# Far tokens' x and B kept on chip in a hybrid SSD and attention layer: one tile of channels a round is convolved, turned, weighed and multiplied into the scan state

## The chip, the cores and the metric

The kernel runs on the 8 cores of one Trainium2 chip. Each core has TensorE (PE, matrix products), VectorE (DVE), ScalarE (ACT), GpSimd (POOL) and SyncE (SP, which issues DMAs), its on-chip memory SBUF, and the accumulators PSUM that TensorE writes. The metric is the device time of one execution in microseconds, that of the slowest core. Every core computes 256 of the 2048 latent tokens; nothing is exchanged between cores, so each core projects all 2304 tokens (256 of context, 2048 latent) for what its own tokens need from the others.

## The reference, cut to what matters

```python
p_l = h_l @ w_in                      # h: modulated RMSNorm, (2048, 1024)
...
xbc = jax.nn.silu(dwconv_centred(xbc_raw, conv_w, conv_b))     # 5 taps along the tokens
xs, bm, cm = x (16 heads x 64), B (2 groups x 128), C (2 groups x 128)
dt = jax.nn.softplus(dt_raw + dt_bias)                         # per direction and head
...
# ssd_scan, one direction, in chunks of 128 tokens
X = xs * dt
chunk_states = jnp.einsum("bcsgn,bgrcs,bcsgrp->bcgrpn", bc, decay_to_end, X)
state = state * dec + st              # over the chunks
y = y_diag + y_off                    # inside the chunk, and from the state that enters it
...
y_s = rms_norm(y_ssd * silu(z), ssd_norm_g)
out = concat([attention * silu(g_attn), y_s]) @ w_out
new = x + gate * out
```

For a core's own 256 tokens the scan needs all other tokens only through the two states that enter from the left and from the right. A far token's part in them is its x, weighed by dt and by its decay up to the own tokens, times its B: an outer product of B (128 states) with x (64 values a head). The decays depend on dt alone and are known early.

## The kernel before, in words

The kernel is a row of stages with a barrier between them: `stage_front` (norm, k, v and dt of all tokens), `stage_columns` (all other columns of the input projection, and the convolution), `stage_ssd` (the scan), `stage_attention`, `stage_out`. Each stage has a block of code for every engine, and an engine runs its own list strictly in the order in which it is written; engines wait for each other by semaphores. The order is the author's, with no scheduler.

**The column stage, `stage_columns` (line 720).** The products are exact to nearly fp32 by splitting both factors in a high and a low half: `channel_products` (711) makes three matmuls for each of 8 slices of the model width, 24 in all, into one PSUM bank. The low half of the activations is there already; each 128 columns of weights are loaded (`load_w`, 836, 512 KB), ScalarE makes the high half (`high_w`, 989) and GpSimd the low half (`low_w`, 1124). There are 10 rounds, one for each tile of 128 channels of x (8) and B (2). In a round TensorE computes the tile over all 2304 tokens (five blocks, 256 and four of 512, each with its own bank), and then 1 to 7 of the 26 *small jobs* that concern only the 256 own tokens (24 matmuls of 256 columns): C, the attention gate, z and q. After every job a `pe.drain()` tells that its weights are free. ScalarE copies the five blocks into `cells`, GpSimd puts the edges in, VectorE runs the five taps of the convolution over all 2336 columns (`conv`, 1178), ScalarE applies Silu and stores the tile to DRAM as `xb_t` (`store_y`, 1068). A q job has a chain of its own over ScalarE, VectorE and TensorE: take, transpose, square, sum, root, rotate, transpose back, split, store (`take_q`, `turn_in`, `square_q`, `total_q`, `root_q`, `rotate_q`, `turn_q`, `high_q`, `low_q`); from one round to the next one q runs through it.

**The scan stage, `stage_ssd` (1352).** SyncE loads blocks of 256 tokens of x and B back (`load_block`, 1435, ten times; two buffers). TensorE transposes each 128 tokens to rows (`turn`, 1507, ten transposes), VectorE weighs x (`weigh`, 1685), ScalarE copies B, TensorE multiplies B with the weighed x for the 128 tokens (`outer`, 1523), and VectorE adds each block's sum to the two states with a factor of 0 or 1 that tells on which side the block lies (`add`, 1696). Between these in the same lists stands the own chunk: matrices of decays (`ow_sums`, broadcasts of the cumulated steps, four DMAs), masks, the products inside the chunk, the row of the output gate (`add_gate`, 1746). At the end come the products of the state with C (`add_off`, 1778) and the gating with z.

## Time and profile before

| | us |
|---|---|
| Median of 3 runs | 1046.19 (1044.27 to 1049.48) |
| The profiled execution | 1046.07 |
| Its span on the slowest core (core 2) | 1044.3 |
| Spans of the 8 cores | 1022.8 to 1044.3 |
| PE busy | 872.6 (84%) |
| DVE busy | 684.2 (66%) |
| POOL busy | 411.1 (39%) |
| ACT busy | 352.0 (34%) |
| L1188 on DVE, the taps of the convolution, x40 | 165.9 |
| L714 and L715 on PE, products of the rounds, x400 each | 151.9 and 150.1 |
| DMA of x and B back, ow_xb, x10 | 1280 KB each |

The column stage lies at about 229 to 591 us, the scan stage at 594 to 742. Busy times are sums over the whole span; matmuls overlap, so that TensorE's busy time is more than what its work needs. A duration in a row is that of one instruction or, where rows are merged, from the start of the first to the end of the last, and what stands in brackets is the idle time before it and what ended it. "issue" is a wait for nothing that the profile shows.

### The profile page before, as it was taken

The page shows a single profiled execution, that of the slowest core. Times are in us where ns is not written, and L with a number is a line of the kernel's source. Part 1 is how long each engine was busy: PE and PEld are TensorE (multiplying, and loading weights), DVE is VectorE, ACT ScalarE, POOL GpSimd, SP SyncE. Part 2 cuts the span into 40 slices and gives each one's busy share as a digit, 9 for nine tenths or more (in the row PEclk, how much of TensorE's full clock was granted, in tenths as well). Part 3 has the DMA queues.
Part 4 walks back from the last instruction along what each step waited for, and adds up shares of the span by engine and source line. Part 5 has one row for each costly group of instructions (what it writes and reads, how often), then busy time and mean ns, then how long its engine had stood idle before and what let it go on. Part 6 is the DMA issues. An engine that isn't in the chain of part 4 may idle for free. (4 is left out here: it accounts for less than half of the span.)

```text
span 1044.3 us, 11629 instructions; the slowest of 8 cores (1022.8 to 1044.3 us)
## 1 busy us (share of the span) xinstructions
PE 872.6 (84%) x4389; PEld 640.5 (61%) x4389; DVE 684.2 (66%) x726; ACT 352.0 (34%) x596; POOL 411.1 (39%) x255
## 2 busy tenths in 40 slices
PE   4957979959989999999999474678479999999597
PEld 2356878958878888888888452435334334344285
DVE  1378999542664676556775453898386777767683
ACT  3344353332233333433334210110114444445351
POOL 1317474002442544223442404641306555557440
PEclk9877777868999999999999887789559999989899
DMA  8764111132252334423244478850593544000110
GB/s 258 232 208 136 54 50 59 60 87 66 72 137 60 107 77 121 118 67 104 77 120 126 130 215 225 242 171 1 109 228 103 126 150 117 20 11 6 33 49 40
DMA packets 123746, 114.10 MB, mean 109 GB/s; under 512 B 7305, under 2 KB 110633, under 8 KB 122923
## 3 DMA queue, kind: packets, MB, share of 16 engines
q1 hardware_dynamic: 106827, 96.06, 33.1%
q10 hardware_dynamic: 16864, 17.30, 4.9%
q8 instruction: 35, 0.57, 0.2%
q14 instruction: 20, 0.16, 0.1%
HBM read 88.93 MB, written 24.42 MB: 109 GB/s over the span
## 5 line engine op out<-in xcount | busy, mean ns | idle before, releaser
L1188 DVE SCALAR_TENSOR_TENSOR cm_y<-cm_cells,cols,cm_y 128x2336 f32<-128x2336 f32 x40 | 165.9, 4148 | 1.4
L714 PE MATMUL cm_acc<-h_hi,cm_w_hi 128*128 128x512 f32 (+1 forms) x400 | 151.9, 380 | 12.4 <-DVE first_lo L85 6.9
L715 PE MATMUL cm_acc<-h_lo,cm_w_hi 128*128 128x512 f32 (+1 forms) x400 | 150.1, 375 | 0.0
L2268 DVE TENSOR_REDUCE at_top<-at_ps_max 128x2 f32<-128x1024 f32 (+1 forms) x80 | 85.5, 1113 | 57.9 <-PE at_ps_max L2135 57.4
L2224 ACT ACTIVATE at_prob<-at_ps_s 128x512 f32<-128x512 f32 x144 | 80.5, 596 | 113.7 <-PE at_ps_s L2115 112.3
L1129 POOL TENSOR_TENSOR cm_w_lo<-cm_w_raw,cm_w_hi 128x1024 fp32r<-128x1024 f32 x27 | 99.3, 3677 | 23.9 <-ACT cm_w_hi L997 22.3
L2071 POOL TENSOR_TENSOR at_sum_pool<-at_sum_pool,at_prob 128x1024 f32<-128x1024 f32 x32 | 77.4, 2418 | 70.1 <-ACT at_prob L2224 68.8
L716 PE MATMUL cm_acc<-h_hi,cm_w_lo 128*128 128x512 f32 (+1 forms) x280 | 103.8, 371 | 0.0
L714 PEld LDWEIGHTS cm_acc<-h_hi,cm_w_hi 128*128 128x128 f32 x400 | 77.8, 194 | 26.5 <-DVE first_lo L85 7.3
L715 PEld LDWEIGHTS cm_acc<-h_lo,cm_w_hi 128*128 128x128 f32 x400 | 78.0, 195 | 12.0
L2162 PE MATMUL at_ps_o<-at_prob,at_v 128*64 128x512 f32 x288 | 81.4, 647 | 0.0
L1151 POOL TENSOR_TENSOR cm_cells<-cm_cells,cm_halo 128x14 f32<-128x14 f32 (+1 forms) x40 | 7.6, 223 | 173.9 <-ACT cm_cells L1004 173.9
L714 PE MATMUL cm_small<-h_hi,cm_w_hi 128*128 128x256 f32 (+1 forms) x208 | 61.0, 293 | 10.3 <-issue 6.0
L2115 PE MATMUL at_ps_s<-at_q,at_k_hi 128*128 128x512 f32 x144 | 67.5, 469 | 0.0
L2115 PEld LDWEIGHTS at_ps_s<-at_q,at_k_hi 128*128 128x128 f32 x144 | 28.5, 198 | 56.6 <-ACT at_prob L2224 37.8
L1517 PE MATMUL ow_ps_x<-ident,ow_xb 128*128 128x128 f32 x160 | 27.0, 324 | 43.2 <-DMA ow_xb<-xb_t 29.1
L531 POOL TENSOR_TENSOR x_low<-x_low,fr_rstd 128x512 f32<-128x512 f32 (+1 forms) x30 | 39.5, 1348 | 52.8 <-DVE fr_rstd L596 52.8
L2135 PE MATMUL at_ps_max<-at_k_hi,at_q 64*128 64x512 f32 (+1 forms) x80 | 36.2, 517 | 28.0 <-DVE at_top L2268 16.3
L2115 PE MATMUL at_ps_s<-at_q_shift,at_k_lo 128*128 128x512 f32 x144 | 59.2, 411 | 0.0
L356 PE MATMUL fr_k_acc<-fr_wk_hi,h_hi 128*128 128x256 f32 x144 | 49.7, 345 | 11.3 <-ACT fr_raw L482 9.1
L715 PE MATMUL cm_small<-h_lo,cm_w_hi 128*128 128x256 f32 (+1 forms) x208 | 59.0, 283 | 0.0
L716 PEld LDWEIGHTS cm_acc<-h_hi,cm_w_lo 128*128 128x128 f32 x280 | 53.5, 191 | 8.9
(270 smaller groups left out, 2077.7 us busy)
## 6 DMA issues: line engine op xcount, KB each, us to landing
cm_w_raw<-in_w_in_dram SPq DMA_DIRECT2D x27, 512.0 KB, 4.7
ow_xb<-xb_t SPq DMA_DIRECT2D x10, 1280.0 KB, 12.3
xb_t<-cm_y ACTq DMA_DIRECT2D x10, 1152.0 KB, 5.0
staging<-in_ada_w_dram SPq DMA_DIRECT2D x4, 2048.0 KB, 24.2
x_low<-in_x_t_dram SPq DMA_DIRECT2D x4, 2048.0 KB, 21.9
ou_early_raw<-in_w_out_dram SPq DMA_DIRECT2D x16, 512.0 KB, 7.3
first_w<-in_w_in_dram SPq DMA_DIRECT2D x9, 512.0 KB, 4.6
at_k_hi<-k_t SPq DMA_DIRECT2D x8, 576.0 KB, 9.9
```

What stands on the lines that cost most here:

```text
L356: pe.matmul(to, h_hi[:, k, tok], hi[:, k], start=(k == 0), stop=False)
L531: pool.tensor_tensor(x_part(g, k), x_part(g, k), rstd[:, g % 2, 0:BLOCKS[g][1]], ALU.mult).then_inc(x_scaled_pool, 1)
L714: pe.matmul(bank, w_hi[:, k], h_hi[:, k, tok:tok + width], start=(k == 0), stop=False)
L715: pe.matmul(bank, w_hi[:, k], h_lo[:, k, tok:tok + width], start=False, stop=False)
L716: last = pe.matmul(bank, w_lo[:, k], h_hi[:, k, tok:tok + width], start=False, stop=(k == KD - 1))
L1129: pool.tensor_tensor(w_lo[i % W_RING], w_raw[i % W_RING], w_hi[:, i % HI_RING].bitcast(F32), ALU.subtract).then_inc(w_split, 1)
L1188: dve.scalar_tensor_tensor(out, src[:, k:k + width], tap, out, ALU.mult, ALU.add).then_inc(done, 1)
L2071: pool.tensor_tensor(sum_pool[:], left, pair_of(st.m, q).rearrange("p t c -> p (t c)"), ALU.add).then_inc(pool_added, 1)
L2115: last = pe.matmul(bank, k[:, u * P:(u + 1) * P], x.rearrange("p r t -> p (r t)"), start=first, stop=not first)
L2162: last = pe.matmul(ps_o[odd * ODD:odd * ODD + HEAD_DIM, :], v[:, first + odd, g * HEAD_DIM:(g + 1) * HEAD_DIM], pair_of(m, first // 2)[:, ...
L2224: act.activation(pair_of(st.m, u // 2)[:, u % 2], ps_s[:, (u % 2) * HEADS_Q:(u % 2 + 1) * HEADS_Q], ACT.Exp).then_inc(exp_done, 1)
L2268: dve.tensor_reduce(top[:, r:r + 2, x:x + 1], pair, AX.X, ALU.max).then_inc(chunk_top, 1)
```

## The change

The column stage now has ten rounds of the channel tiles first, in the order B0, x0 to x3, B1, x4 to x7, and all 26 small jobs after them. The store to DRAM and `load_block` go. While TensorE computes round r, the tile of round r-1 is finished on chip: VectorE convolves it in two halves, ScalarE applies Silu, TensorE transposes its 18 pieces of 128 tokens in five groups (`turn_group`), VectorE weighs x from PSUM (`weigh`), ScalarE keeps B as rows (`take_b`), and TensorE multiplies B with the weighed x (`multiply`), one 128x128 product for each piece and, for the context, for each direction, into a PSUM region with a slot for each of nine blocks. VectorE then adds the slots to the two states for these 128 channels (`combine`). Only the own tokens' rows and B go to DRAM. The drains are gone; weights are freed by the counts of finished jobs. Five accumulating banks and two for small jobs become three for both. Weights have two slots for high and low halves until the eighth small job and then three and four; from the twelfth small job on VectorE makes every other low half. The scan stage holds only the own chunk; its lists are newly ordered, and VectorE takes some of GpSimd's work.

```diff
-            sync.dma_start(first_w[:], w_in[:, :, OFF_XBC:OFF_XBC + P]).then_inc(first_landed, 16)
+            sync.dma_start(first_w[:], w_in[:, :, OFF_XBC + WIDTH:OFF_XBC + WIDTH + P]).then_inc(first_landed, 16)
...
+    channels = [X_T, *range(X_T // GROUPS), X_T + 1, *range(X_T // GROUPS, X_T)]
+    TURNS = ((2, 3, 0, 1), (4, 5, 6, 7), (8, 9, 10, 11), (12, 13, 14, 15), (16, 17))
+        small = [("plain", m) for m in range(GROUPS + WIDTH // P)]
+        for q in range(Q_JOBS):
+            small += [("q", q), ("plain", GROUPS + WIDTH // P + q)]
+        LATE = ROUNDS + TAIL
+        raw_slot, raw_before = slots(LATE, 4)
+        lo_slot, lo_before = slots(LATE, 4)
+        hi_slot, hi_before = slots(LATE, 3)
+        BY_DVE = [i == 0 or (i >= ROUNDS + 12 and i % 2 == 0) for i in range(JOBS)]
...
+            def turn_group(r, i):
+                n = NT * r + i
+                if i == 0:
+                    pe.wait_ge(silu_a, r + 1)
+                if i == 2:
+                    pe.wait_ge(silu_b, r + 1)
+                if n >= TURN_BANKS:
+                    wait_taken(n - TURN_BANKS)
+                for at, tile in enumerate(TURNS[i]):
+                    last = pe.transpose(turn[n % TURN_BANKS][:, at * P:(at + 1) * P], tile_of(tile), keep["ident"][:])
+                last.then_inc(turned, 1)
...
+            def multiply(r, i):
...
+                for at, (tile, _, blk) in enumerate(groups[i]):
+                    last = pe.matmul(sums[:, blk], b_rows[:, FAR_OF[tile]], xw[:, (NG * x + i) % 2, at],
+                                     start=tile % 2 == 0, stop=tile % 2 == 1)
...
-                pe.drain().then_inc(w_used, 1)
...
+                    if b == 0 and r >= 2:
+                        multiply(r - 2, 4)
+                    if b == 2 and r >= 1:
+                        turn_group(r - 1, 0)
+                        turn_group(r - 1, 1)
+                    if b == 3 and r >= 1:
+                        turn_group(r - 1, 2)
+                        multiply(r - 1, 0)
+                    if b == 4 and r >= 1:
+                        multiply(r - 1, 1)
+                        turn_group(r - 1, 3)
+                        multiply(r - 1, 2)
+                        turn_group(r - 1, 4)
+                        multiply(r - 1, 3)
...
+                users = [b for b in (hi_before[i], lo_before[i]) if b is not None]
+                if users:
+                    act.wait_ge(acc_done, done_after[max(users)])
...
-            def store_y(j):
...
+            for r in range(ROUNDS):
+                conv_half(r, 0)
+                conv_half(r, 1)
+                if r:
+                    combine(r - 1)
+                after_conv(r)
...
+            combine(ROUNDS - 1)
+            low_w(ROUNDS + 12)
+            for q in range(Q_JOBS):
+                if q:
+                    low_q(q - 1)
+                total_q(q)
+                rotate_q(q)
+                low_w(ROUNDS + 14 + 2 * q)
...
-            def load_block(m):
...
+            part_forward(0)
+            mask_products()
+            part_forward(1)
             weigh_own(0)
             weigh_own(1)
+            lesser(0)
+            take_own_state(0)
+            take_own_state(1)
...
```

On TensorE the end of a round now reads as follows. `cm_turn` is the bank of the transposes, `cm_sums` the slots of the blocks, `cm_acc` the bank of the projection. Now:

```order
L716 MATMUL cm_acc<-h_hi,cm_w_lo 128x512
L1002 MATMUL cm_sums<-cm_xw,cm_b_rows 128x128 x4
L965 MATMUL cm_turn<-ident,cm_y 128x128 x4
L1002 MATMUL cm_sums<-cm_xw,cm_b_rows 128x128 x4
L965 MATMUL cm_turn<-ident,cm_y 128x128 x2
L1002 MATMUL cm_sums<-cm_xw,cm_b_rows 128x128 x4
L714 MATMUL cm_acc<-h_hi,cm_w_hi 128x256
```

Before, a round's last block was followed by one q's two transposes and the small jobs; these transposes and products stood in the scan stage.

ScalarE's list around one q, before, where `cm_q_lines` takes a q job, `cm_w_hi` is a high half of weights, and `cm_cells` and `cm_y` are the tile of the round:

```order
L1038 ACT_TABLE_LOAD
L1038 ACTIVATE cm_small_out<-cm_small 128x256
L1041 DMA gate_t<-cm_small_out 128x256
L997 ACTIVATE cm_w_hi<-cm_w_raw 128x1024
L1047 ACTIVATE cm_q_lines<-cm_small 128x256
L997 ACTIVATE cm_w_hi<-first_w 128x1024
L1071 ACTIVATE cm_y<-cm_y 128x2336
L1074 DMA xb_t<-cm_y 1152x1x256
L1004 ACTIVATE cm_cells<-cm_acc 128x256
L1004 ACTIVATE cm_cells<-cm_acc 128x2x256
L1057 ACTIVATE cm_q_work<-cm_turn 128x256
L1060 ACTIVATE cm_q_work<-cm_turn 128x256
```

And now, among the last small jobs, from one table load for Silu to the taking of the next q:

```order
L1218 ACT_TABLE_LOAD
L1218 ACTIVATE cm_small_out<-cm_acc 128x256
L1221 DMA z_t<-cm_small_out 128x256
L1197 ACTIVATE cm_t_hi<-cm_turn 128x256
L1200 DMA q_t<-cm_t_hi 128x256
L1249 ACTIVATE cm_q_work<-cm_turn 128x256
L1252 ACTIVATE cm_q_work<-cm_turn 128x256
L1133 ACTIVATE cm_w_hi<-cm_w_raw_late 128x1024
L1257 ACT_TABLE_LOAD
L1257 ACTIVATE cm_q_rms<-cm_q_ss,eps 128x4
L1206 DMA q_t<-cm_t_lo 128x256
L1237 ACTIVATE cm_q_lines<-cm_acc 128x256
```

The tile of the round no longer stands between two q's; eight such periods follow each other.

## Rows read from the trace of the kernel before

**Rows 1.** stretches: us, busy PE, PEld, DVE, ACT, POOL, clock, DMA, GB/s.

```profile
264.00:591.00 327.00, 311.00 (x1738) 269.01 (x1736) 212.44 (x153) 120.92 (x166) 131.34 (x77) 0.99 0.36 100
...
594.00:743.00 149.00, 98.43 (x420) 65.23 (x420) 104.12 (x87) 20.05 (x35) 45.66 (x16) 0.80 0.53 156
```

**Rows 2.** timeline of TensorE in one round: start us, duration us, engine, line.

```profile
408.69 0.36 PE L714 MATMUL cm_acc<-h_hi,cm_w_hi 128*128 128x256 f32 x1 [0.26 <-issue]
...
411.63 0.40 PE L714 MATMUL cm_acc<-h_hi,cm_w_hi 128*128 128x512 f32 x1
...
417.11 0.38 PE L898 MATMUL cm_turn<-ident,cm_q_lines 128*128 128x128 f32 x2
...
434.37 0.35 PE L714 MATMUL cm_small<-h_hi,cm_w_hi 128*128 128x256 f32 x1 [0.29 <-issue]
...
437.73 0.36 PE L714 MATMUL cm_small<-h_hi,cm_w_hi 128*128 128x256 f32 x1 [0.26 <-issue]
```

**Rows 3.** waits of TensorE from 264 to 591: total, times, longest.

```profile
PE cm_small L714 <- POOL cm_w_lo L1129: 4.3, 3, 1.6
...
PE cm_acc L714 <- POOL cm_w_lo L1129: 3.6, 2, 2.7
```

**Rows 4.** timeline of SyncE's and VectorE's queues at the scan stage's ends.

```profile
594.68 0.37 SPq L1439 DMA_DIRECT2D ow_xb<-xb_t  x1
...
720.48 1.29 DVE L1786 TENSOR_TENSOR ow_off<-ow_ps_x,own_cols 128x512 f32<-128x512 f32 x2
...
742.20 1.29 SPq L1958 DMA_DIRECT2D at_q<-q_t  x2
```

**Rows 5.** DMA from 594 to 681: queue, packets, MB, share of 16 engines.

```profile
q1 hardware_dynamic: 21505, 18.80, 76.2%
```

**Rows 6.** timeline of TensorE, transposes and fp32 products of the scan stage.

```profile
606.98 1.06 PE L1544 MATMUL ow_ps_state<-ow_ct,ow_bt 128*128 128x128 f32 x8
...
612.76 1.04 PE L1517 MATMUL ow_ps_x<-ident,ow_xb 128*128 128x128 f32 x8
...
613.63 0.38 PE L1519 MATMUL ow_ps_b<-ident,ow_xb 128*128 128x128 f32 x2
```

**Rows 7.** instructions on tile cm_y: durations in ns, min/median/max.

```profile
L1188 DVE SCALAR_TENSOR_TENSOR cm_y<-cm_cells,cols,cm_y x40: 2650/4668/4881, 280.2 to 580.7; 128x2336 f32<-128x2336 f32 x40
```

**Rows 8.** timelines of GpSimd and VectorE, one round and the sums over tiles.

```profile
404.49 2.38 POOL L1129 TENSOR_TENSOR first_lo<-first_w,cm_w_hi 128x1024 fp32r<-128x1024 f32 x1 [1.61 <-ACT cm_w_hi L997]
...
407.73 8.56 POOL L1129 TENSOR_TENSOR cm_w_lo<-cm_w_raw,cm_w_hi 128x1024 fp32r<-128x1024 f32 x2 [0.86 <-ACT cm_w_hi L997]
...
252.00 3.12 DVE L1237 TENSOR_TENSOR cm_y<-cm_y,cm_small 128x16 f32<-128x16 f32 x30
```

**Rows 9.** VectorE groups from 594 to 743: busy us, mean ns, idle before.

```profile
L1692 DVE TENSOR_TENSOR ow_xw<-ow_ps_x,far_cols 128x1024 f32<-128x1024 f32 x18 | 21.9, 1217 | 8.3 <-PE ow_ps_b L1519 7.8
...
L1738 DVE TENSOR_TENSOR ow_w<-ow_w,ow_w_back 128x2048 f32<-128x2048 f32 x2 | 4.6, 2278 | 0.0
```

**Rows 10.** timeline of ScalarE in one round.

```profile
372.05 1.28 ACT L1038 ACT_TABLE_LOAD   x1
...
373.35 0.38 ACT L1038 ACTIVATE cm_small_out<-cm_small 128x256 f32<-128x256 f32 x1
...
373.76 0.33 ACTq L1041 DMA_DIRECT2D gate_t<-cm_small_out  x1
...
374.21 1.06 ACT L997 ACTIVATE cm_w_hi<-cm_w_raw 128x1024 fp32r<-128x1024 f32 x1 [0.48 <-DMA cm_w_raw<-in_w_in_dram]
...
392.66 0.39 ACT L1057 ACTIVATE cm_q_work<-cm_turn 128x256 f32<-128x256 f32 x1
...
396.69 1.28 ACT L1065 ACT_TABLE_LOAD   x1
...
397.98 0.30 ACT L1065 ACTIVATE cm_q_rms<-cm_q_ss,eps 128x4 f32<-128x4 f32 x1
```

**Rows 11.** the page's DMA issues: count, KB each, us to landing.

```profile
cm_w_raw<-in_w_in_dram SPq DMA_DIRECT2D x27, 512.0 KB, 4.7
```

More of the change, by code:

```diff
@@ L927, in _ @@
                         sums_of_decays()
[L928 removed]
+                    if r == 0 and b == NB - 1:
                         turn_sums()
[L930 to L951 removed]
```

900 lines of the change are left out of this document (518 added, 382 removed).

## The prediction

> **What bounds the kernel now.** I read the table of stretches first: in the column stage (264 to 591 us) TensorE is busy 311.0 of 327 us at a granted clock of 0.99, and VectorE 212 of 327; in the scan stage (594 to 743) TensorE is busy 98 of 149 at 0.80 while the DMA engines are 0.53 busy [rows 1]. Then TensorE's timeline of one round: 24 matmuls of 256 columns take 2.94 us (408.69 to 411.63), 24 of 512 columns 5.48 (411.63 to 417.11), so a tile of channels over all tokens (one block of 256, four of 512) is 24.9 us; but a small job of 24 x 256 columns repeats every 3.36 us (434.37 to 437.73) and shows "issue" before it [rows 2]: 0.42 us go at the drain behind each job. The column stage is TensorE end to end; it waits for another engine only 7.9 us in all, on GpSimd's low halves of the weights [rows 3]. The scan stage runs from SyncE's first DMA at 594.68 to the next stage's first at 742.20, 147.5 us [rows 4], and its one busy queue moved 18.80 MB in the first 87 [rows 5]. So the change moves far tokens' work out of a stage that waits for DMA into one whose TensorE is full. The question is which of the two prices is larger.
>
> **The sum is made against the profiled execution, 1046.07 us (span 1044.3 and 1.8 around it)**; the median of the runs is 1046.19, the same.
>
> **Column stage, what TensorE gets.** (a) 10 rounds x 18 transposes. Eight in the scan stage start at 612.76 and the next two at 613.63: 0.109 us each [rows 6]; 180 x 0.109 = 19.6 us. (b) 8 rounds x 18 products of 128x128 in plain fp32. Four such products stand as 8 records in 1.06 us, the last's 0.16 of overlap off: 0.225 each [rows 6]; 144 x 0.225 = 32.4 us. I found no cost of switching between the kinds (two transposes in the middle of a round cost it 0.22 us). (c) The drains go: 36 jobs x 0.42 = 15.1 us less, and the 7.9 us of waits for weights inside the old order go or are counted anew below. Net 52.0 - 23.0 = +29.0.
>
> **Rounds: does VectorE keep up?** A round grows to 24.9 + 2.0 + 4.0 = 30.9 us. VectorE's taps: four of 2336 columns at 2.65 us when alone, 4.67 with a GpSimd operation beside them [rows 7], and one of about 1.5. GpSimd has one low half a round, 2.38 us alone and 4.3 with VectorE [rows 8]: it costs VectorE 2.0. Cut in two halves the taps gain five instructions at about 0.26: 12.3 + 1.3 + 2.0 = 15.6. Sixteen state additions of 128 columns: 30 small chained ones take 3.12 us, 0.104 each [rows 8]; with 112 columns more about 0.2 each, 3.2; bounds 0.17 and 0.35 (no overlap), 2.7 and 5.6. Six weighings, 1.22 us per 1024 columns [rows 9], about 3.3. VectorE is busy 22 of 31 us. What counts is its order: both halves of the convolution, then the additions, then the first two weighings, and TensorE's third group of transposes waits for those. They are ready about 15.4 + 3.2 + 1.1 = 19.7 us into the round, and TensorE asks at 2.94 + 0.45 + 5.48 x 3 + 0.9 = 20.7. No wait, 1 us of cover; with additions at 0.35 it is 1.4 us a round, +10. I take 0.
>
> **The tail, smalls 0 to 11.** All 26 small jobs now stand behind the ten rounds, the first twelve with only two slots for high and low halves. Small n+2 cannot start until small n is done, ScalarE has taken it (0.4 and a DMA issue, 0.86 in all), made the high half (1.06) [rows 10], and GpSimd the low half. That is 4.4 us with GpSimd alone (2.4), 5.5 at 3.5, against 2.94 of small n+1. GpSimd is slowed while VectorE convolves the last tile, and its operations then block VectorE: each of the first four low halves costs about 3.5 us, less than 4.3 since the taps are shorter. The smalls then go about every 3.5 us, and the C tiles (6 and 7) add a chain: ScalarE stands at C's Silu until VectorE's taps are done, and these stand behind the last weighing, which needs transposes issued after small 7. Small 9's high half is queued behind that, small 11's behind the second C. Following it job by job I get 55.3 us for twelve, where TensorE's own work is 12 x 2.95 + 2.0 + 4.3 = 41.7: +13.6. Bounds: +8 (low halves 2.4 throughout), +20 (4.3, the old stage's back-to-back price [rows 8]).
>
> **The tail, smalls 12 to 25: q.** Before, one q and one plain job stood in each 32 us round, so ScalarE's q work was hidden. Now they alternate with nothing between. ScalarE's row of one period, by starts: table for Silu 1.30, Silu 0.41, DMA 0.45, high q 0.41 and DMA 0.46, square and copy 0.53, high half 1.08, table for Sqrt 1.29 and Sqrt 0.30, DMA 0.47, taking q 0.41, high half 1.08 [rows 10]: 8.2 us, where TensorE needs 2 x 2.95 + 0.44 = 6.3. ScalarE is in order and sets the pace; the last q then has its whole chain (square, sum, root, rotation, transpose, split, store) with nothing beside it. The stage's first DMA of the scan comes 16 us later than TensorE alone would give. Bounds: 0 (ScalarE's steps hidden) and +22. A switch of tables is priced at its row: the load takes 1.28 us and the Silu starts 1.30 after it [rows 10], so nothing more is added for the 16 switches. The Trainium skill (ScalarE: Activation LUTs, What ACT_TABLE_LOAD costs) says that each switch to another set also costs a drain of about 1.38 us; by that rule the tail would be an estimated 22 us longer. The trace disagrees so far: no gap stands beside either load.
>
> Column stage in all: 29.0 + 13.6 + 16 = +58.6; the scan stage starts near 653.
>
> **Scan stage.** Gone: ten loads of 1.28 MB, 200 transposes, the outer products. Left is the own chunk, and VectorE's list in written order. Its second instruction pair needs the last broadcast of the decay sums, behind 6.1 MB of others; the queue moved 18.80 MB in 87 us at 0.762 busy, 284 GB/s while busy [rows 5]: 21.5 us, with 3 for start and landing, 24.5 (bounds 18 and 30, at 390 and 225 GB/s). Then, all on VectorE: seven of 2048 columns at 2.28 and 22 of 1024 at 1.22 [rows 9], 42.8; waits for TensorE between the two own states (2.0), for gate weights reloaded late in a ring of three (2.7, a load lands in 4.7 [rows 11]) and for the first product with the state (1.3), 6.0; GpSimd's port 6 (0 to 10). From the first instruction on off to the next stage the list is unchanged, 720.48 to 742.20, 21.7 [rows 4]. Sum 24.5 + 42.8 + 6.0 + 6 + 21.7 = 101 against 147.5: -46.5 (bounds -57 and -36). The old TensorE clock of 0.80 there does not matter, VectorE is the chain. What is late next is VectorE itself.
>
> Forecast: 1046.1 + 58.6 - 46.5 = **1058 us**.
>
> **Rivals.** (A) Not slower: the tail is covered. If ScalarE overlaps what I add up and weights come early, smalls cost TensorE's time only, the 13.6 and 16 shrink to 3 in all: 1058 - 27 = 1031. For it: ScalarE's "by starts" prices hold waits that may be absent, and 4.4 is barely above 2.94 + a transposed group. Against it: two slots, and an 8.2 us row sum in which ScalarE shows no gap. It decides once a q period is under 7 us. Chance 0.14. (B) VectorE late in every X round: all taps at 4.67, +6 us, against 1 us of cover, so about 4.3 us x 8: 1058 + 34 = 1092. For it: the old median is 4.67. Against: that came from three low halves a round, now one. 0.06. (C) The scan stage gives less: the queue keeps its mean over all 87 us, 216 GB/s [rows 5], so the last broadcast lands at 31 us, and GpSimd's port costs 10: 111.5 instead of 101, 1068. For it: all loads are issued at once and the broadcasts are small-grained. Against: the old mean holds waits for free buffers. 0.14. (D) Each of the 16 table switches of the tail, now on ScalarE's path, empties the engine for another load's length, 1.28 us, which the old rounds could hide: 1058 + 20 = 1078. The rows show no such gap [rows 10], 0.03. This is the drain of the Trainium skill's rule above. That the state arrives late and the far work is not out of the scan stage after all is excluded: its last addition stands about 65 us before the scan stage starts.
>
> **How the numbers follow.** Forecast case 0.63, its own range 1046 to 1068. Rivals A 0.14, B 0.06, C 0.14, D 0.03. The range to hold 8 in 10: 1036 to 1074, from half of A's gain to C with one more unit of tail. About 0.5% (5 us) is what a measurement of this kernel can tell from no change. Faster than 1041: A and 0.04 of my case, 0.18. Within: 0.17, where the tail is half as dear or the scan stage gains 55. Slower: 0.65.
>
> **What would show it.** Right: TensorE's rounds near 30.9 us with no wait before the third group; cm_acc jobs of the tail waiting for low halves of weights, every 3.5 to 5 us; q jobs in pairs every 8.2 us with ScalarE full; the scan stage's first DMA near 653 and its length near 101, with VectorE full after its first 25 us. Wrong: waits of TensorE on weighed tiles of several us a round (B), q periods near 6.3 (A), or a scan stage under 90 us.

## The result: slower by 3.4%, about three times the forecast step

Five runs of each kernel on one chip: 1046.19 us before (1042.49 to 1071.69), 1085.71 us changed (1075.08 to 1112.64), a ratio of 1.0336 with an interval of 1.0287 to 1.0385. A few of these runs, and of those below, were disturbed (a lower clock on one die); the ratios leave them out. The forecast was 1058 (1036 to 1074): the sign came out, the size did not, and the time lies outside the range.

The profiled execution took 1082.52 us, its slowest core is core 6. The page's first line and the stretches of the trace (the columns of [rows 1]; 316 to 532 us are rounds, 532.0 to 590.4 the first twelve small jobs, 590.4 to 649.0 the q jobs, 659.6 to 758.2 the scan stage):

```profile
span 1080.7 us, 12157 instructions; the slowest of 8 cores (1057.4 to 1080.7 us)
```

```profile
316.00:532.00 216.00, 216.00 (x1187) 187.91 (x1186) 147.39 (x204) 47.41 (x69) 23.64 (x36) 0.97 0.10 24
...
532.00:590.40 58.40, 47.38 (x353) 45.93 (x351) 41.60 (x59) 19.81 (x28) 34.03 (x19) 0.91 0.52 138
590.40:649.00 58.60, 49.07 (x365) 47.36 (x363) 32.63 (x82) 44.27 (x68) 16.07 (x7) 0.89 0.49 137
659.60:699.20 39.60, 2.04 (x8) 1.78 (x8) 3.62 (x5) 1.28 (x1) 13.13 (x5) 0.50 0.81 169
699.20:758.20 59.00, 28.08 (x81) 18.02 (x82) 48.27 (x30) 4.99 (x4) 13.66 (x4) 0.54 0.25 80
```

The reader is to see five things. The rounds are full (216.0 busy of 216.0) with VectorE at 147.4. The twelve small jobs behind them are not (47.4 of 58.4), nor are the q jobs (49.1 of 58.6), where ScalarE is busy 44.3. The first 40 us of the scan stage have next to no work on any engine, with DMA at 0.81. And TensorE's clock is at 0.50 and 0.54 for most of the scan stage, where it was 0.80 before [rows 1].

The stages, read for every core from three rows of its trace (TensorE's first product of the column stage, SyncE's first DMA of the scan stage and of the next), median of the eight cores, with all later runs:

| kernel | column stage, us | scan stage, us | ratio to before (95%) |
|---|---|---|---|
| before | 360.5 | 145.0 | 1 |
| changed | 426.7 | 113.8 | 1.0336 (1.0287 to 1.0385) |
| e1, large DMAs for the sums | 429.0 | 106.5 | 1.0276 (1.0242 to 1.0310) |
| e2, no table switches | 422.7 | 115.1 | 1.0299 (1.0268 to 1.0329) |
| e3, late low halves by VectorE | 420.6 | 114.5 | 1.0289 (1.0255 to 1.0323) |
| e4, C's Silu one job later | 426.1 | 115.0 | 1.0375 (1.0325 to 1.0425) |
| e5, e2 and e3 | 413.1 | 115.1 | 1.0245 (1.0151 to 1.0338) |
| e6, e1, own bank, gate on TensorE | 429.1 | 94.0 | 1.0184 (1.0113 to 1.0255) |
| e7, e1 and idle transposes | 428.1 | 104.9 | 1.0233 (1.0162 to 1.0305) |
| e8, before with large DMAs | 360.9 | 143.8 | 0.9952 (0.9903 to 1.0000) |
| e9, e6 with its lists in another order | 427.0 | 98.2 | 1.0204 (1.0141 to 1.0267) |
| e10, six low halves left out | 422.1 | 116.2 | 1.0307 (1.0231 to 1.0383) |
| e11, e5 and e9 | 412.6 | 96.5 | 1.0038 (1.0011 to 1.0065) |
| e12, e11, gate products first | 414.6 | 90.8 | 0.9990 (0.9956 to 1.0024) |

The last column is the ratio of the whole kernel's time. A stage that an edit does not touch moves by 1 to 3 us between these profiles; smaller differences of a stage are not read. On medians the column stage grew by 66.2 (forecast 58.6) and the scan stage shrank by 31.2 (forecast 46.5). On the slowest cores of the two profiled executions it is 363.5 to 431.8 and 147.5 to 119.4. The forecast was made on those (422.1 and 101): 9.7 us too little in one, 18.4 in the other, and what lies around them came out 3.7 shorter, together the 24.5 us between 1058 and 1082.5.

### The profile page after: what moved, and what is told of

Its sections match the earlier page's. It is cut to its first block and busy times, and to the rows that moved or that the text cites. A ratio compares the mean times of both kernels' runs of the same rounds, so it can differ in the third digit from the quotient of the medians.

```text
span 1080.7 us, 12157 instructions; the slowest of 8 cores (1057.4 to 1080.7 us)
## 1 busy us (share of the span) xinstructions
PE 867.3 (80%) x4585; PEld 658.0 (61%) x4585; DVE 694.4 (64%) x930; ACT 352.7 (33%) x603; POOL 340.7 (32%) x244
## 5 line engine op out<-in xcount | busy, mean ns | idle before, releaser
L714 PE MATMUL cm_acc<-h_hi,cm_w_hi 128*128 128x512 f32 (+2 forms) x560 | 203.7, 364 | 18.9 <-POOL cm_w_lo L1334 9.5
L715 PE MATMUL cm_acc<-h_lo,cm_w_hi 128*128 128x512 f32 (+2 forms) x560 | 198.8, 355 | 0.0
L716 PE MATMUL cm_acc<-h_hi,cm_w_lo 128*128 128x512 f32 (+2 forms) x544 | 193.2, 355 | 0.0
L1400 DVE SCALAR_TENSOR_TENSOR cm_y<-cm_cells,cols,cm_y 128x1036 f32<-128x1036 f32 (+1 forms) x80 | 137.9, 1723 | 2.8
L714 PEld LDWEIGHTS cm_acc<-h_hi,cm_w_hi 128*128 128x128 f32 x560 | 111.8, 200 | 33.0 <-POOL cm_w_lo L1334 10.7
L715 PEld LDWEIGHTS cm_acc<-h_lo,cm_w_hi 128*128 128x128 f32 x560 | 111.9, 200 | 11.8
L716 PEld LDWEIGHTS cm_acc<-h_hi,cm_w_lo 128*128 128x128 f32 x544 | 107.2, 197 | 13.1
L1148 ACT ACTIVATE cm_cells<-cm_acc 128x512 f32<-128x512 f32 (+1 forms) x50 | 27.8, 557 | 213.3 <-PE cm_acc L716 174.4
L1334 POOL TENSOR_TENSOR cm_w_lo<-cm_w_raw,cm_w_hi 128x1024 fp32r<-128x1024 f32 x12 | 31.7, 2638 | 84.7 <-ACT cm_w_hi L1133 84.7
L357 PE MATMUL fr_k_acc<-fr_wk_lo,h_hi 128*128 128x256 f32 x144 | 46.3, 321 | 0.0
## 6 DMA issues: line engine op xcount, KB each, us to landing
x_low<-in_x_t_dram SPq DMA_DIRECT2D x4, 2048.0 KB, 22.2
```

Of the source, the lines that this page charges most:

```text
L357: pe.matmul(to, h_hi[:, k, tok], lo[:, k], start=False, stop=False)
L714: pe.matmul(bank, w_hi[:, k], h_hi[:, k, tok:tok + width], start=(k == 0), stop=False)
L715: pe.matmul(bank, w_hi[:, k], h_lo[:, k, tok:tok + width], start=False, stop=False)
L716: last = pe.matmul(bank, w_lo[:, k], h_hi[:, k, tok:tok + width], start=False, stop=(k == KD - 1))
L1400: dve.scalar_tensor_tensor(out, src[:, k:k + width], tap, out, ALU.mult, ALU.add).then_inc(done, 1)
```

## Where the scan stage's gain went

VectorE's timeline in the scan stage of the changed kernel (start us, us, engine, line, in brackets the wait before it):

```profile
699.23 2.29 DVE L1910 TENSOR_TENSOR ow_sums<-ow_sums,own_cols 128x2048 f32<-128x2048 f32 x1 [15.06 <-DMA ow_sums<-cs_rows]
701.44 7.47 DVE L1932 TENSOR_TENSOR ow_off<-ow_own_rows,own_cols 128x1024 f32<-128x1024 f32 x2
708.83 3.98 DVE L1957 TENSOR_TENSOR ow_sums<-ow_sums 128x2048 f32<-128x2048 f32 x1
```

Its waits there (in all, times, longest), and the DMA queue of the first 41 us (packets, MB, share of 16 engines):

```profile
DVE ow_sums L1910 <- DMA ow_sums<-cs_rows: 39.2, 2, 24.1
DVE ow_off L2010 <- PE ow_ps_x L1846: 4.3, 1, 4.3
DVE ow_inner L1947 <- PE ow_ps_state L1804: 3.9, 1, 3.9
```

```profile
DMA packets 9568, 6.96 MB, mean 170 GB/s; under 512 B 287, under 2 KB 9119, under 8 KB 9568
...
q1 hardware_dynamic: 9568, 6.96, 80.4%
...
ow_sums<-cs_rows SPq DMA_DIRECT2D x4, 1024.0 KB, 18.6
```

The second chunk's sums start at 699.23, 39.6 us after 659.59, where I had 24.5. VectorE waits 39.2 us for the two pairs. The queue is busy 80% and yet moves only 170 GB/s, which is 211 while busy; the forecast took 284 [rows 5]. Nearly all of its packets are under 2 KB: 6.96 MB in 9568 are 727 bytes each. SyncE cannot issue the DMAs at once either: the first pair has landed 21.0 us into the stage, and the second pair is issued only from 674.17 to 684.60 (VectorE's and SyncE's timelines).

```profile
680.55 2.29 DVE L1910 TENSOR_TENSOR ow_sums<-ow_sums,own_cols 128x2048 f32<-128x2048 f32 x1 [24.12 <-DMA ow_sums<-cs_rows]
...
674.17 10.43 SPq L1732 DMA_DIRECT2D ow_sums<-cs_rows  x2
```

**e1.** The sums in two DMAs, and the own rows behind both pairs instead of between them:

```diff
-            for c in range(OWN_TILES):
-                cut = slice(c * P, (c + 1) * P)
-                for d in range(2):
-                    sync.dma_start(sums[d][:, :, cut], ...broadcast_to([P, SSD_HEADS, P])).then_inc(cs_landed[c], 16)
-                if c == 0:
-                    sync.dma_start(own_rows[:], ...)
+            for d in range(2):
+                sync.dma_start(sums[d][:], ...broadcast_to([P, SSD_HEADS, OWN])).then_inc(cs_landed[0], 16)
+            sync.dma_start(own_rows[:], ...)
```

> The changed kernel, with the broadcasts of the decay sums as two DMAs of 2 MB (one a direction, both chunks at once, 16 KB contiguous for each partition) in place of four of 1 MB in pieces of 512 bytes, and the own rows behind them. Same bytes. In the changed kernel VectorE starts the second chunk's sums at 699.2 us, 39.6 us after the stage's first DMA at 659.6, where I had forecast 24.5. Theory P (the small packets are what is slow): all sums land within 20 us of the stage's start, the stage falls from 119.5 us to about 103, the kernel from a ratio of 1.034 to about 1.019 of before. Rival B (bytes, or the other cores' traffic, set the rate): sums land after 28 to 31 us, rows after 37 to 40, the stage stays at 117 to 121 and the ratio at 1.03.

The same views of e1, whose scan stage starts at 659.58 (the last line is SyncE's issue of both pairs):

```profile
DMA packets 2866, 8.79 MB, mean 215 GB/s; under 512 B 305, under 2 KB 1969, under 8 KB 2610
...
q1 hardware_dynamic: 2866, 8.79, 70.1%
```

```profile
679.93 2.29 DVE L1907 TENSOR_TENSOR ow_sums<-ow_sums,own_cols 128x2048 f32<-128x2048 f32 x1 [23.53 <-DMA ow_sums<-cs_rows]
...
683.46 4.37 DVE L1907 TENSOR_TENSOR ow_sums<-ow_sums,own_cols 128x2048 f32<-128x2048 f32 x1
...
661.01 0.90 SPq L1730 DMA_DIRECT2D ow_sums<-cs_rows  x2
```

Theory P holds for the landing: 8.79 MB in 2866 packets go at 215 GB/s, 307 while busy, and both chunks' sums are there after 20.3 us, the second one's operation 23.9 us in. That is 15.7 us earlier, the missing 15.1 of the forecast's term. A part of it comes from the own rows, 1.28 MB that no longer stand ahead of the second pair; that their place is not the whole cause is shown by the first 20.4 us of the two stages, in which 2.88 MB moved with the small pieces and 5.49 with the large ones, so that half of the sums landed in the time of all of them. Whether moving the small pieces or issuing them (10.43 us for a pair, 0.90 in e1) is what limits was not separated. Over the eight cores the second chunk's operation starts 25.7 to 39.6 us into the stage in the changed kernel (median 34.7) and 22.2 to 24.4 in e1 (median 23.9): the page shows the worst core. So the stage lost 7.3 us by the median and 13.0 on the slowest cores of the two profiles, where I had expected 16; the kernel's ratio, 1.0276 for an expected 1.019, overlaps with that of the changed kernel. The Trainium skill (DMA: Bandwidth & Descriptors, Specifications) puts the smallest transfer for full rate at 512 bytes. Each piece of the four DMAs was 512 bytes, and with them the queue moved 211 GB/s while busy, for 307 with the large ones: for such broadcasts these runs disagree.

**e8.** The same edit in the kernel before the change.

```diff
-                if m < 3 + 2 * OWN_TILES:
-                    c, d = (m - 3) // 2, (m - 3) % 2
+                if m < 3 + OWN_TILES:
+                    d = m - 3
+                    sync.dma_start(sums[d][:], ...broadcast_to([P, SSD_HEADS, OWN])).then_inc(cs_landed[0], 16)
```

> The kernel before the change, with the decay sums broadcast in two DMAs of 2 MB with 16 KB contiguous for each partition instead of four of 1 MB in 512-byte pieces. Theory Q (the small pieces cost the old stage the same queue time, but there the loads of x and B were late too): the scan stage of before, 145.0 us (median of the cores), loses 5 to 12 us, ratio 0.99 to 0.995. Rival R (the old stage was bound by its list of transposes, weighings and additions behind the barrier of each block, not by the queue): within 3 us of 145, ratio 0.997 to 1.0.

145.0 became 143.8, the size that Rival R gave; the ratio of 0.9952 lies where Theory Q put it, with an interval up to 1. The edit bought the old stage nothing that can be told apart, but not because its list never waited for the sums. On core 2 of each, the old kernel first:

```profile
DVE ow_sums L1732 <- POOL ow_sums L1480: 7.9, 1, 7.9
```

```profile
DVE ow_sums L1731 <- POOL ow_sums L1479: 10.8, 1, 10.8
```

GpSimd's operation on the first chunk's sums starts 40.8 to 46.6 us into the old stage and 41.4 to 48.9 in e8, and VectorE waits 7.0 to 12.7 us for it in one and 9.6 to 11.8 in the other. In e8 the first chunk needs both DMAs of 2 MB, issued between the blocks, so its sums came no earlier, and the run does not say what the small pieces cost the old stage. What the old trace does show is other work: VectorE is busy 20.1 of the first 39.6 us of its stage, and 3.6 of 39.6 in the changed kernel.

The forecast took the queue's speed from a stretch in which the blocks of x and B (ten of 1.28 MB) were most of the bytes. Their packets were small too: 18.80 MB in 21505 are 874 bytes each. By packets the two stretches are nearer than by bytes: one held an engine of the queue for 49 ns then (87 us x 16 x 0.762 / 21505) and for 55 in the changed kernel (41 x 16 x 0.804 / 9568), an estimate from these rows. A view of the old stretch by kind of DMA had the nearer row, 17.1 us from issue to landing for one broadcast:

```profile
ow_sums<-cs_rows SPq DMA_DIRECT2D x4, 1024.0 KB, 17.1
```

**The rest of the scan stage** is VectorE's list: 58.9 us from there to its first instruction of the last part (758.15). One of the listed operations (2.3 us) was done ahead of it, so that the forecast's 54.8 are 52.5 for the same work. It waits 10.0 us in it for the forecast's 6.0: 8.3 for TensorE, where I had 3.3, and 1.7 for gate weights, where I had 2.7. The same four products of the own state, before and in the changed kernel:

```profile
611.04 1.88 PE L1558 MATMUL ow_ps_state<-ow_off,ow_own_rows 128*128 128x512 f32 x4
...
614.33 1.95 PE L1558 MATMUL ow_ps_state<-ow_off,ow_own_rows 128*128 128x512 f32 x4 [0.32 <-DVE ow_inner L1723]
```

```profile
706.12 3.60 PE L1804 MATMUL ow_ps_state<-ow_off,ow_own_rows 128*128 128x512 f32 x4 [39.95 <-DVE ow_off L1932]
714.10 3.75 PE L1804 MATMUL ow_ps_state<-ow_off,ow_own_rows 128*128 128x512 f32 x4 [4.37 <-DVE ow_inner L1947]
```

1.88 and 1.95 us became 3.60 and 3.75. The granted clock is 0.50 in the 40 us before them, in which TensorE has 2.0 us of work: the lower of its two levels, 1.2 GHz. In the old kernel, with the far tokens' transposes and products around them, it was 1.00 (609 to 619 us), the upper, 2.4 GHz. "The old TensorE clock does not matter" was wrong: VectorE waits 3.9 us for the second state and 4.3 for the first product with the state (L1846), where I had 2.0 and 1.3.

**e7.** On top of e1, transposes nobody reads, to hold the clock up:

```diff
+            def keep_busy(n):
+                for _ in range(n):
+                    pe.transpose(ps_b[0][:, 0:P], keep["ident"][:], keep["ident"][:])
             products_of_b_and_c()
+            keep_busy(130)
             own_state(0)
+            keep_busy(20)
             own_state(1)
+            keep_busy(50)
             within_chunk(0)
+            keep_busy(20)
             within_chunk(1)
+            keep_busy(20)
```

> The changed kernel with the two large DMAs, and 240 transposes of the identity, whose results nobody reads, put into TensorE's waits of the scan stage. There its granted clock was 0.50 until the own states and 0.54 after. Theory H (what VectorE waits for in TensorE is as long as it is because the clock has fallen): the clock stays at or near 1.0 in these stretches, the four state products take 1.9 us instead of 3.75, the waits of 3.94 and 4.14 us become about 2 each, the stage 102 to 103 us instead of 106.5. Rival N (the clock does not follow such work, or the filling itself is late): stage 106 or longer, waits as before.

A stretch and the own states in TensorE's timeline, first on core 4, then on core 6, the slowest:

```profile
662.00:667.00 5.00, 5.00 (x48) 5.00 (x47) 0.00 (x0) 0.00 (x0) 0.00 (x0) 1.00 1.00 330
...
680.06 3.78 PE L1801 MATMUL ow_ps_state<-ow_off,ow_own_rows 128*128 128x512 f32 x4 [7.39 <-DVE ow_off L1938]
...
688.02 1.95 PE L1801 MATMUL ow_ps_state<-ow_off,ow_own_rows 128*128 128x512 f32 x4 [1.73 <-DVE ow_inner L1953]
```

```profile
662.00:690.00 28.00, 20.68 (x138) 20.43 (x138) 6.71 (x6) 1.28 (x1) 6.66 (x2) 0.69 0.93 278
...
702.05 2.36 PE L1801 MATMUL ow_ps_state<-ow_off,ow_own_rows 128*128 128x512 f32 x4 [0.71 <-DVE ow_inner L1953]
```

On core 4 the clock was at 1.00 from 662 us on, while the transposes ran. The 130 of them ended 7.4 us before the first own state (6.2 to 8.2 on the eight cores), and its four products took 3.78 us again. The second state came 1.7 us behind its filling and took 1.95 us, as on the cores 0 to 5; there VectorE's wait fell from 3.9 to 2.1, as Theory H said. On the cores 6 and 7, where the granted clock reached 0.81 at most, the products took 2.36 and the wait was 2.5. The other wait stayed (3.5 to 4.6, for 3.3 to 4.3 in e1): ahead of its products stand four of the gate's row. The stage lost 1.6 us by the median, which fits the one wait and is also within what profiles differ by. So it is shown that these products take twice as long at the lower level, and that work in front of them gives 1.8 us of one wait back; that a filling which lasts would give the forecast's 4 us is not.

**e6.** On top of e1, what is on VectorE's chain is taken off it:

```diff
                 pe.wait_ge(xw_done, d + 1)
-                if d:
-                    pe.wait_ge(own_taken, d)
+                bank = (ps_state, ps_x[1])[d]
...
+            def gate_products(k):
+                pe.wait_ge(ada_landed[k], 16)
+                for half in range(2):
+                    last = pe.matmul(ps_b[half][0:1, :], keep["silu_c"][:, 0, k:k + 1],
+                                     ada_gate[:, k % ADA_RING, half * 512:(half + 1) * 512], start=k == 0,
+                                     stop=k == KD - 1)
...
-            for k in range(3):
-                add_gate(k)
```

> The changed kernel with the two large DMAs for the decay sums, the second own state in a PSUM bank of its own, and the row of the output gate multiplied by TensorE (two products of 512 columns for each of eight blocks of weights) in place of VectorE's eight operations of 1.28 us. With the large DMAs alone the scan stage was 106.5 us (median of the cores). Theory L (VectorE's list is the chain of the stage from the landing on): 3.9 us of waiting for the second state, 10.2 us of operations and 2.1 us of waits for reloaded gate weights go: 90 to 93 us. Rival M (TensorE, at half clock, becomes the chain: 16 gate products of about 1 us each stand before the products of the chunks): 98 or more.

106.5 became 94.0, just above Theory L's 90 to 93: VectorE's list is the chain, as the forecast said. VectorE's wait for the first product with the state grew from 4.3 to 5.3 us.

**e9.** On top of e6, own rows first, and all of VectorE's work that needs no decay sums ahead of them (GpSimd's list is turned round in the same way):

```diff
+            sync.dma_start(own_rows[:], dram["rows"].rearrange("c p m -> p c m")).then_inc(rows_landed, 16)
             for d in range(2):
                 sync.dma_start(sums[d][:], ...
...
-            part_forward(0)
             mask_products()
-            part_forward(1)
             weigh_own(0)
             weigh_own(1)
-            lesser(0)
             take_own_state(0)
             take_own_state(1)
+            for d in range(OWN_TILES):
+                pass_own_chunk(d)
             sum_weights(0)
-            decay_weights(0)
             weights_of_last()
-            lesser(1)
             sum_weights(1)
+            part_forward(0)
+            part_forward(1)
+            lesser(0)
+            lesser(1)
+            decay_weights(0)
             decay_weights(1)
```

> The changed kernel with the large DMAs, the second own state's bank and the gate's row on TensorE (scan stage 94.0 us, median of the cores), and the lists of the scan stage in another order: the own rows are loaded ahead of the decay sums, and VectorE and GpSimd do first what needs no decay sums (masks, own states, the state's way through the own chunks, the products' weights, the skip), about 20 us of VectorE's list, and then the decays. Theory L (until the sums have landed, 20 to 24 us after the stage's start, VectorE waits for nothing but the DMA, and all that work fits before it): stage 70 to 76 us. Rival M (the masks and rows themselves land late, or GpSimd's operations stretch VectorE's by more than 5 us): 80 or more.

98.2 where e6 had 94.0: 4 us lost and nothing gained. VectorE's waits, and TensorE's timeline:

```profile
DVE ow_y L2009 <- PE ow_ps_x L1809: 15.8, 2, 10.7
DVE ow_cb L1949 <- PE ow_ps_state L1785: 11.5, 1, 11.5
```

```profile
711.25 7.06 PE L1809 MATMUL ow_ps_x<-ow_own_rows,ow_w 128*128 128x64 f32 x32 [19.54 <-DVE ow_w L1977]
718.24 7.56 PE L1820 MATMUL ow_ps_b<-ow_ada_gate,silu_c 128*1 128x512 f32 x12
```

Both of Rival M's mechanisms are there, and a third. VectorE waits 11.5 us for the first product of B and C and 2.6 for the own rows, and three of its operations take 8.8 us more than alone, beside GpSimd. So the work that was to fit before the sums lasted until 43 us into the stage, and VectorE is through with the weights of both chunks after 56, for 62 in e6. The weights of the first chunk are later than there (54 us for 49), as the new list makes both chunks' together. Then VectorE waits 15.8 us for TensorE: 32 products of 128x64 take 7.06, and twelve products of the gate stand before the next 32 for 7.56. TensorE had become the chain. e12 moves only these:

```diff
-            for k in range(3):
+            for k in range(KD):
                 gate_products(k)
             within_chunk(0)
-            for k in range(3, 6):
-                gate_products(k)
             within_chunk(1)
-            for k in range(6, KD):
-                gate_products(k)
```

## The tail of the column stage

TensorE's waits in the two parts of the tail of the changed kernel, one of ScalarE's waits in the second part, and VectorE's and GpSimd's timelines in two neighbouring q periods:

```profile
PE cm_acc L714 <- POOL cm_w_lo L1334: 9.5, 6, 3.4
PE cm_acc L714 <- POOL cm_w_lo_late L1334: 1.6, 1, 1.6
```

```profile
PE cm_turn L1027 <- DVE cm_q_work L1591: 14.0, 5, 5.4
...
ACT cm_t_hi L1197 <- PE cm_turn L1027: 8.3, 5, 3.0
```

```profile
596.30 2.44 DVE L1591 TENSOR_TENSOR cm_q_work<-cm_q_work 128x256 f32<-128x256 f32 x1
```

```profile
605.10 0.43 DVE L1591 TENSOR_TENSOR cm_q_work<-cm_q_work 128x256 f32<-128x256 f32 x1
```

```profile
596.12 2.34 POOL L1334 TENSOR_TENSOR cm_w_lo_late<-cm_w_raw_late,cm_w_hi 128x1024 fp32r<-128x1024 f32 x1 [5.55 <-ACT cm_w_hi L1133]
```

The same addition of 256 columns takes 0.43 us, and 2.44 when it meets a low half of GpSimd (596.12 to 598.46). TensorE's turn of the q hangs on it, ScalarE's next step on that turn, and so ScalarE, which the forecast had as full, waits 8.3 us for TensorE. The Trainium skill (Trainium Architecture — The Big Picture, What this means for kernel authors) has the port that VectorE and GpSimd share as an exclusive lock, not a split: by that rule this addition waits until GpSimd's operation is done, and these rows agree: it ends 0.28 us behind it.

**e2 and e3.** Two causes for the 8.97 us of a q period (17.94 for two; the mean of six is 8.72), where the forecast had 8.2: ScalarE's table loads, and this addition.

```diff
-                act.activation(small_out[:, s], product[:, 0:OWN], ACT.Silu).then_inc(acc_free, 1)
+                is_z = m >= GROUPS + WIDTH // P
+                act.activation(small_out[:, s], product[:, 0:OWN], ACT.Copy if is_z else ACT.Silu).then_inc(acc_free, 1)
...
+            act.wait_ge(z_landed, 16)
+            act.activation(z[:], z[:], ACT.Silu).then_inc(z_silu, 1)
```

> The changed kernel with z stored without Silu in the column stage and Silu applied by ScalarE in the scan stage, where it is idle, so that the sixteen table switches between Silu and Sqrt in the last sixteen small jobs go. In the changed kernel two q periods take 17.9 us. Theory T (ScalarE's row with its two table loads of 1.28 us sets the period): 8.9 us a period become 6.4 to 6.9, the column stage is 15 to 18 us shorter, ratio about 1.018. Rival V (the loop goes over VectorE's rotation, whose last addition takes 2.44 us instead of 0.43 when GpSimd makes a low half, and the turns behind it): 8.9 become 8.3 at best, the column stage 4 to 6 us shorter, ratio about 1.029.

```diff
-        BY_DVE = [i == 0 or (i >= ROUNDS + 12 and i % 2 == 0) for i in range(JOBS)]
+        BY_DVE = [i == 0 or i >= ROUNDS + 12 for i in range(JOBS)]
...
             low_w(ROUNDS + 12)
+            low_w(ROUNDS + 13)
...
                 low_w(ROUNDS + 14 + 2 * q)
+                low_w(ROUNDS + 15 + 2 * q)
```

> The changed kernel with all low halves from the twelfth small job on made by VectorE (1.21 us each) and none by GpSimd, whose operation stretches VectorE's 0.43 us addition to 2.44 in every other period. Theory T (ScalarE's table loads set the q period): the two periods of 17.9 us stay above 17, the column stage changes by less than 3 us, ratio 1.031 to 1.034. Rival V (VectorE and GpSimd's port set it): the periods lose about 2 us in each second one, 16 us a pair, column stage 6 to 8 us shorter, ratio about 1.027.

Without the tables the column stage lost 4.0 us, without GpSimd 6.1: Rival V both times. ScalarE's timeline in e3, and its waits over seven periods:

```profile
605.99 1.28 ACT L1218 ACT_TABLE_LOAD   x1
607.29 0.38 ACT L1218 ACTIVATE cm_small_out<-cm_acc 128x256 f32<-128x256 f32 x1
...
613.81 1.28 ACT L1218 ACT_TABLE_LOAD   x1
```

```profile
ACT cm_t_hi L1197 <- ACT cm_small_out L1218: 3.4, 7, 0.5
...
ACT cm_small_out L1218 <- PE cm_acc L716: 0.9, 1, 0.9
```

Now a period is 7.82 us (613.81 - 605.99), and ScalarE waits for another engine 0.9 us in all. So its row sum is 7.8, not 8.2, it was the second limit, and the first was one that the forecast had counted only among the first twelve jobs. The drain of Rival D is not there: the Silu starts 1.30 us after its load starts, as in [rows 10].

**e5.** Both:

> The changed kernel with both edits of the tail at once: no table switches (z stored without Silu, Silu in the scan stage) and all low halves from the twelfth small job on by VectorE. Alone the first took 4.0 us off the column stage (median of the cores, 426.7 to 422.7) and the second 6.1 (420.6), where a q period fell from 8.97 to 7.81 us with no gap in ScalarE's list. Theory I (two limits stand one behind the other: VectorE's blocked addition, then ScalarE's two loads of 1.28 us): together more than the sum, a period is what TensorE needs, 6.6 to 6.8 us, and the column stage is 410 to 413 us. Rival J (the edits add up): 416 to 417.

```profile
PE cm_turn L1027 <- DVE cm_q_work L1592: 5.1, 2, 4.7
```

-13.6 us against 10.1 for the two alone, and six periods of 6.56 us each in TensorE's timeline (599.70 to 639.08): Theory I. The 3.5 us beyond the sum are little more than what profiles differ by; the period carries the reading. The one long wait left is 4.7 us at the chain of the last q.

**e4.**

```diff
-                if n - C_AT - 1 in range(GROUPS):
-                    finish_c(n - C_AT - 1)
+                if n - C_AT - 2 in range(GROUPS):
+                    finish_c(n - C_AT - 2)
```

> The changed kernel with ScalarE's Silu for each of the two C tiles one small job later in its list, so that the high half of the weights of small job 9 no longer stands behind it. In the changed kernel ScalarE waits 8.24 and 6.18 us at these two Silus, and TensorE 3.37 and 1.56 us for low halves behind them. Theory C (that queue is what the wait is): the 3.37 us wait goes or shrinks below 1 us, twelve small jobs take 54 to 55 us instead of 58.2, ratio about 1.031. Rival S (two slots for the weights set the pace whatever stands between): the waits move to the next job, the twelve stay within 1 us of 58.2.

```profile
PE cm_acc L714 <- POOL cm_w_lo L1334: 6.3, 4, 2.5
PE cm_acc L714 <- POOL cm_w_lo_late L1334: 4.7, 2, 4.0
```

Jobs 0 to 11 wait 11.0 us, for 11.1 in the changed kernel, the longest now 4.0 before job 11: Rival S. The stage did not move. Its ratio of 1.0375 is above the changed kernel's with overlapping intervals, which no stage of its profile explains; I leave that open.

**e10.** Low halves of small jobs 2 to 7 left out, so the products of these jobs use another tile's low half:

```diff
+        NO_LOW = range(ROUNDS + 2, ROUNDS + TAIL)
...
-                if i >= JOBS or BY_DVE[i]:
+                if i >= JOBS or BY_DVE[i] or i in NO_LOW:
                     return
```

> The changed kernel without the low halves of the weights of small jobs 2 to 7 (GpSimd's operation is left out and the products use what is in the slot). In the changed kernel small jobs 0 to 11 take 58.2 us (532.2 to 590.4 on the slowest core), with TensorE waiting 1.5, 0.2, 2.1, 0.5 and 1.8 us before jobs 2 to 6. Theory S (two slots: each weight can only be started when the job two before is done, and the chain take, high half, low half is longer than one job): the six waits go, and with them the slower products after a wait; the twelve take 51 to 52.5 us. Rival K (the C tiles' chain over VectorE sets the pace, the weights only seem to): jobs 8 and 9 wait that much longer, the twelve stay above 56.

```profile
PE cm_acc L714 <- POOL cm_w_lo_late L1337: 4.2, 1, 4.2
PE cm_acc L714 <- POOL cm_w_lo L1337: 3.4, 1, 3.4
```

The twelve took 52.0 us (536.8 to 588.8) on the slowest core, as Theory S said, 6.2 less than in the changed kernel; the stage's median fell by 4.6, and the ratios of the two kernels can't be told apart. The wait before job 9 stays at 3.4 us, and the one before job 11 grew from 1.6 to 4.2, so a part of Rival K is there as well. They stand behind C's tiles, and e4 moved them without shortening them (4.9 us together, 4.7 in e4); whether more slots or an earlier C would take them away was not tried.

## All of it together

**e11** joins e5 and e9, **e12** also the early gate products.

> All of it together: tail without table switches, its late low halves by VectorE, and the scan stage in the new order. From the single runs the column stage should be 413 us (median of the cores) and the scan stage as in the run with the new order; if that is 72, the sum is 485 against 506.8 of before, a ratio of 0.98 (0.975 to 0.99). Rival: Silu on z, now in the scan stage behind the decays on ScalarE, is on the path there: 4 us more, ratio 0.985 to 0.995.

> The kernel with all edits together, with TensorE's gate products all ahead of the products of the chunks, in the 20 us in which it waits for VectorE's weights. In the run with all edits VectorE waited 5.1 and 9.4 us before its two additions of the chunks' products, because four and then two blocks of gate weights were multiplied, at about 1 us for 512 columns, between and behind the chunks' products. Theory M (TensorE at half clock has become the chain of the scan stage there): the second wait falls to about 4 us and the scan stage from 96.5 to 86 to 90 us, with a column stage of 412.6 the sum is 499 to 503 against 506.8, ratio 0.987 to 0.996. Rival W (the reloads of the gate weights, which wait for freed buffers, only move the wait ahead of the chunks' products): the stage stays at 95 or more, ratio 1.00.

e11: 412.6 and 96.5, the sum of its parts, 1.0038. The forecast of 0.98 hung on a scan stage of 72 that e9 did not give. e12: 90.8, a little over the 86 to 90 that Theory M gave, 1043.49 us and a ratio of 0.9990, where it gave 0.987 to 0.996: no difference from before that can be measured. Theory M's mechanism holds: in core 0 of the two kernels VectorE's wait for the second chunk's products fell from 9.4 (e11, the second row) to 5.6 us (e12, the first).

```profile
DVE ow_y L2010 <- PE ow_ps_x L1812: 10.7, 2, 5.6
```

```profile
DVE ow_y L2014 <- PE ow_ps_x L1812: 14.6, 2, 9.4
```

So no version of the changed kernel here beats the old one. With e12 the column stage is 54.1 us longer than before and the scan stage 54.2 shorter. Of the first, 29.0 are TensorE's added work less the drains and the old waits, by the forecast's terms, and 16.5 what the first twelve small jobs take beyond TensorE's own work (58.2 for 41.7, read in the changed kernel). The other 8.6 I have not split; the wait of 4.7 at the last q is among them. How much of the new order in the scan stage would also help the old kernel was not tried.

## Why the prediction was wrong, step by step

- **TensorE's added work: near.** TensorE waits for nothing in the rounds (no row of waits from 316 to 532). Two rounds start their first product at 347.74 and 379.16:

```profile
347.74 0.37 PE L714 MATMUL cm_acc<-h_hi,cm_w_hi 128*128 128x256 f32 x1
```

```profile
379.16 0.37 PE L714 MATMUL cm_acc<-h_hi,cm_w_hi 128*128 128x256 f32 x1
```

  31.4 us a round against 30.9. The granted clock is 0.97 there where it was 0.99 [rows 1]; that and the many changes of kind are candidates for the half microsecond, and I have not separated them. It adds nothing to the miss of the stage: from its first product to small job 0 the column stage takes 304.4 us, and the forecast's terms leave 306.0 for it (363.5 - 23.0 + 52.0, less 83.0 for the 26 small jobs and the last tile's work in the tail, and 3.5 for the q's transposes).
- **VectorE keeps up (Rival B): right.** It is busy 22.4 us in this round, forecast 22, and nothing waits for it.
- **The drains: right.** Small jobs 0 and 8, with nothing to wait for, take 2.95 and 2.96 us, where the old ones repeated every 3.36 [rows 2]. Of the seven pairs among the q jobs four take 5.94 to 6.16 us. The three that start behind a wait of over 2 us for the turn take 6.94 to 7.49, which the forecast had nothing for.
- **Small jobs 0 to 11: right mechanism, 58.2 us for 55.3.** 11.1 us are waits for low halves. What I left out is that products after a wait are slower: jobs 9 and 10 take 8.6 us together instead of 6.0, and the stretch has a clock of 0.91.
- **The q jobs: the term "8.2 us per period, by ScalarE's row", and the last q.** From small job 12 to the scan stage's first DMA it is 69.2 us, where the forecast's terms give 60.8. Six periods take 8.72 on the trace, because VectorE's last addition in the q chain meets GpSimd's low half in every other one: 3.1 us. From the start of the last pair it is 16.9 us (642.67 to 659.59) for 11.6: 5.3 us for the last q's chain, which the forecast named and under-priced; a wait of 5.4 for VectorE stands in it. ScalarE's row sum itself was 0.4 too high, and ScalarE did not set the pace.
- **The scan stage's landing: the term "21.5 us at 284 GB/s while busy, with 3 for start", and the step that failed most.** 39.6 for 24.5 (34.7 by the median of the cores). Its lower bound of speed, 225 GB/s (30 us), did not hold the 211 either. And the term took the queue as busy throughout, where it was busy 0.80: 6.1 MB at the mean of 170 GB/s are 36 us. I took the queue's mean, where a row for these very broadcasts was to be had (shown at e8). This is Rival C's mechanism at more than twice its price (31 us).
- **The scan stage's waits for TensorE: the term "6.0 us" and the sentence on the clock.** 10.0 us, since a state's four products went from 1.9 to 3.7 us at the lower clock. VectorE's loss beside GpSimd (6 forecast, 6.8 by the rows of 7.47 and 3.98 us against 2.35 and 2.28 alone) and the last part (21.7, measured 20.9) came out.
- **The range.** The named misses all add time, and share a cause: each row was priced in the company it had before. I had let the bounds of the terms stand as if they were independent, and cut the range at Rival C.

The measured sum on the slowest cores: 1058 + 15.1 (landing) + 3.3 (rest of the scan stage) + 9.7 (column stage) - 3.7 (around them) = 1082.4, against 1082.52. The 9.7 are -1.6 in the rounds, 2.9 in the first twelve small jobs and 8.4 behind them. Even with the landing as forecast this would be 1067: the sign would stand, inside the range.

## What to carry to other kernels

When work moves out of a stage, ask what it did there besides taking time: here it gave VectorE work for half of the time in which the decay sums landed, and TensorE's clock was up for the products that remained. Price a transfer by a row with the same shape of pieces and by when it can be issued, not by the queue's mean. And when a chain goes over three engines, remove its limits together: one alone gave 4 and 6 us, both 13.6, and behind VectorE's list stood TensorE's.

## What the hardware showed that I had not expected

- With the broadcasts in 512-byte pieces the queue moves 211 GB/s while busy, with 16 KB for each partition in one piece 307; and SyncE's issue of a pair takes 10.43 us behind the others, for 0.90.
- A VectorE operation of 0.43 us became 2.44 when it met a GpSimd operation of 2.34: it lost nearly the whole length, so what matters is how often they meet.
- Idle transposes of 128x128 raised the granted clock from 0.50 to 1.00 on core 4 and to 0.81 on core 6. Four products that started 1.7 us behind such a filling took 1.95 us, four that started 7.4 us behind one took 3.78.
